# A hybrid decoder step: the first stage's products in plain float instead of high and low parts, and another order of ScalarE's work

## The chip, the core and the metric

The kernel runs on one core of a Trainium2 chip. The metric is the time on the device, in microseconds, from start to end of one execution. The core's engines (TensorE for matrix products, VectorE, ScalarE, GpSimd, and SyncE, which here only starts transfers) run side by side and wait for each other by semaphores. In the profile they are called PE (with its weight loads apart as PEld), DVE, ACT, POOL and SP.

## The reference

One inference step of one layer, for a prompt of 1024 tokens and 8 single sample tokens (1032 rows of 1024 numbers in all). Everything is float32.

```
proj = x @ w_in                                # (1032 x 1024) by (1024 x 5656)
z, xbc, dt, u_m, v_m, o_m, i, f = split(proj)  # z, v_m, o_m: by token;  xbc, u_m: by channel
xbc, u_c = silu(causal_conv(xbc)), silu(causal_conv(u_m))   # 4 taps along the tokens
y_s = SSD scan over chunks of 128 tokens (xbc, dt);   h_m = mLSTM scan (u_c, v_m, i, f)
mix = concat(rms_norm(y_s * silu(z)), sigmoid(o_m) * norm(h_m)) @ w_out
x1 = layer_norm(ALPHA * x + mix)
x2 = layer_norm(ALPHA * x1 + PEER(x1))         # top 16 of 16384 experts per head, 8 heads
```

Only the projection, the convolutions and the activations on its parts concern this case.

## The kernel before

The program has three parts, one behind the other, with a barrier of all engines between them: the first stage (the projection, convolutions and gate sums, lines 118 to 512), the scans, and the output product with PEER. The first stage leaves its results in HBM, and the scans load them from there, so no work of the scans overlaps it.

The first stage has three stretches on TensorE.

- **Rows.** 128 columns of weights (`wrow`) hold the gates. For each of the 8 blocks k of 128 input features, and each third of the tokens (344 of them), a product adds into PSUM banks 5 to 7 (L251). ScalarE copies the result out (L323), VectorE and ScalarE make the gates of it, and VectorE later the running sums and maxima (L462 to L483).
- **Channel tiles.** 20 tiles of 128 channels. A tile is three thirds of 344 tokens by 8 blocks k, thus 24 products (L272), into banks 0 to 2 for even tiles and 3 to 5 for odd ones; `q` is the tile's parity and every buffer of the stretch is there twice. ScalarE copies a tile out of PSUM (L339 to L341), stores the ends for the convolution state, waits until VectorE has done the four taps (L496, L498) and applies Silu (L347) and stores the tile. Only then does it come to the next tile's copies.
- **Token tiles.** 12 blocks of 256 columns. Each has 8 tiles of 128 tokens, with 8 products of 128x256 (L299), and one small tile for the 8 sample tokens (L304), whose four partial sums VectorE adds (L507). So there are 96 large tiles and 12 small ones. ScalarE evacuates each (L385, L390) and stores it. Six PSUM banks go round. Between them stand 16 products of PEER's query weights by its keys (L284), 8 matmuls of 128x128 each, on plain float operands.

Rows, channel tiles and large token tiles are computed with a high and a low part of each operand. The high part is the operand rounded to the type fp32r, the low part is the rest in the same type, and each product is three matmuls, high by high, high by low and low by high (`terms`). The parts of x are made by ScalarE (L320, the high part) and VectorE (L450, the low part) as x is loaded in 8 pieces, through six staging buffers. The parts of all weights are made by GpSimd (`split`, L420 and L422), one tile ahead at most. `wchh` and `wchl` in the profile are the two parts of channel weights, `wtkh` and `wtkl` those of token weights. The small tiles and the PEER products (`kyt`, `wqt`) use the operands as loaded.

Order is written out by hand. Each engine's queue is in program order, and an instruction whose semaphore is not there yet holds all behind it.

Of the kernel before, what the change touches and what calls it, by code (L numbers as in the profile page):

```python
# [79 lines left out]
def build(nc, a, o):  # L80
# [17 lines left out]
    with top:  # L98
# [19 lines left out]
        with ExitStack() as ctx:  # L118
# [32 lines left out]
            xst = [w[:, :, :].rearrange("p k n -> p (k n)")[:, 0:NTOK] for w in wtr] + [c[:, :] for c in cv]  # L151
            xst += [t2_all[:, :], mrun_all[:, :]]
            NX = len(xst)
            wrp = [w[:, :, 0:P] for w in wtk[0]]
            wrow = wqt[0][:, :].rearrange("p (k n) -> p k n", k=KD)
            wps = [c[:, 0:KD * NK] for c in cv]

            s_x = [sem(f"x_loaded{i}") for i in range(NX)]
            s_xh, s_xl = sem("x_high_part"), sem("x_split")
            s_wr, s_gb = sem("wrow_loaded"), sem("gate_bias_loaded")  # L160
            s_go = sem("split_go")
            s_rh, s_rp = sem("wrow_high_part"), sem("wrow_split")
            s_ch, s_cp = ([sem(f"chan_weights_{what}{i}") for i in range(2)] for what in ("high_part", "split"))
            s_th, s_tp = ([sem(f"tok_weights_{what}{i}") for i in range(2)] for what in ("high_part", "split"))
# [24 lines left out]
            with nc.Block() as block:  # L189
                @block.sync  # L190
                def _(sp):
                    sp.dma_start(wrow, a["w_row"]).then_inc(s_wr, 16)
                    for q in range(2):
                        sp.dma_start(wcr[q][:, :, :], a["w_ch"][q, :, :, :]).then_inc(s_w[q], 16)
                    for k in range(KD):
                        free(sp, s_xl, k - NX + 1)
                        sp.dma_start(xst[k % NX], a["x_t"][:, k, :]).then_inc(s_x[k % NX], 16)
# [14 lines left out]
                    sp.wait_ge(s_xl, KD)  # L212
                    def w_load(i, n):
                        q = n % 2
                        if isinstance(i, int) and (i, n) == (0, 0):
                            sp.wait_ge(s_rp, 1)
# [13 lines left out]
                    for i in steps(sp, NHC // 4):  # L230
                        for q in range(2):
                            tok_load(i, q)
                            w_load(i, 2 * q)
                            w_load(i, 2 * q + 1)
                    for i in steps(sp, NTB // 2, NHC // 4):
                        for q in range(2):
                            tok_load(i, q)

                @block.tensor
                def _(pe):  # L240
                    def terms(xs, ws):

                        return (xs[0], ws[0]), (xs[0], ws[1]), (xs[1], ws[0])

                    pe.wait_ge(s_rp, 1)

                    def row_terms(k, low):
                        for part in range(3):
                            for u, (x, w) in enumerate(terms((xh, xl), wrp)):
                                if (u == 2) == low:  # L250
                                    last = nc.tensor.matmul(PB[:, 5 + part, 0:TN], w[:, k, :], x[:, k, part * TN:(part + 1) * TN],  # L251
                                                            start=k == 0 and u == 0, stop=k == KD - 1 and u == 2)
                        return last

                    for k in range(KD + 1):
                        if k < KD:
                            pe.wait_ge(s_xh, k + 1)
                            row_terms(k, False)
                        if k:
                            pe.wait_ge(s_xl, k)  # L260
                            last = row_terms(k - 1, True)
                    last.then_inc(s_rw, 1)
                    for i in steps(pe, NCT // 2):
                        for q in range(2):
                            if isinstance(i, int) and q == 1:
                                pe.wait_ge(s_re, 1)
                            pe.wait_ge(s_cp[q], i + 1)
                            free(pe, s_ev[q], i)
                            for part in range(3):
                                for k in range(KD):  # L270
                                    for u, (x, w) in enumerate(terms((xh, xl), wch[q])):
                                        last = nc.tensor.matmul(PB[:, 3 * q + part, 0:TN], w[:, k, :], x[:, k, part * TN:(part + 1) * TN],  # L272
                                                                start=k == 0 and u == 0, stop=k == KD - 1 and u == 2)
# [14 lines left out]
                    def tok_tiles(i, with_products):  # L288
                        for u in range(18):
# [3 lines left out]
                            if t == NCH:  # L293
                                pe.wait_ge(s_tp[q], i + 1)
# [22 lines left out]
                def _(act):  # L317
                    for k in range(KD):
# [1999 lines left out]
```

## Time and profile before

| | |
|---|---|
| three runs, us | 3532.05 (median), 3519.77, 3536.51 |
| the profiled execution, us | 3519.66 |
| its span, first to last instruction, us | 3517.9 |
| mean granted TensorE clock | 0.957 of full |
| PE, DVE, ACT, POOL busy | 90%, 72%, 27%, 49% of the span |
| first stage, by TensorE | 9.6 to 599.5 us of the span |

Times of one instruction are from its start to its modelled end, and matmuls overlap. A matmul's cost in a stream is the distance from one start to the next, not its duration. In rows of a timeline several instructions alike are merged: `x16` are 16 of them, and the time is from the first's start to the last's end. A product on plain float operands shows as two matmul records and two weight loads: L840 (a product of the scans) has 8 matmuls in a chunk and 16 records.

A row of the windows view has the stretch (from:to in us), its length, then the busy time and (in brackets) the instructions of PE, PEld, DVE, ACT and POOL, and at the end the granted TensorE clock as a share of 2.4 GHz, the busy share of the DMA engines, and GB/s.

### The profile page before, as it was taken

The numbers are of one execution on the slowest core, as the hardware profiler recorded it, in microseconds if no ns is written. First come the engines' busy times: TensorE is split into PE (matmuls) and PEld (weight loads), VectorE is DVE, ScalarE is ACT, GpSimd is POOL, SyncE is SP. The second block draws the span as 40 slices with busy tenths as digits, with TensorE's granted clock in tenths as the row PEclk, the third lists the DMA queues.
The fourth block names the chain that finished last, engine by engine and source line by source line (L and its number), as shares of the span: only waits on it lengthen the run. The fifth ranks groups of instructions, "written<-read, shape, count | busy, mean of one in ns | idle before, by whom it ended". The sixth has DMA issues, their size and how long they took to land.

```text
span 3517.9 us, 45887 instructions
## 1 busy us (share of the span) xinstructions
PE 3159.4 (90%) x15111; PEld 2142.2 (61%) x15111; DVE 2543.4 (72%) x5323; ACT 966.6 (27%) x2280; POOL 1738.2 (49%) x1432
## 2 busy tenths in 40 slices
PE   8998998999788888888878666999999999999998
PEld 8998997878433332223234444777677767777764
DVE  6662001699586888888888995777777777777777
ACT  3112222566201111211148873111111111111111
POOL 2322221344125667766664455555555555565553
PEclk9999999899899999999989887999999999999999
DMA  3324432687857999999998999999999999999996
GB/s 110 92 82 160 161 140 93 225 295 272 313 163 253 361 345 356 362 332 341 360 332 325 338 349 364 381 394 392 392 391 398 395 376 382 397 394 389 391 378 242
DMA packets 393200, 1074.39 MB, mean 305 GB/s; under 512 B 56040, under 2 KB 158440, under 8 KB 385952
## 3 DMA queue, kind: packets, MB, share of 16 engines
q0 software_dynamic: 186624, 679.56, 51.5%
q1 hardware_dynamic: 144728, 308.27, 24.1%
q10 hardware_dynamic: 61640, 84.02, 6.6%
q8 instruction: 102, 1.67, 0.2%
q14 instruction: 106, 0.87, 0.1%
HBM read 978.52 MB, written 93.05 MB: 305 GB/s over the span
## 4 chain that ended last, share of the span: by engine, by line
PE 41%; DMA 11%; DVE 9%; issue 6%; POOL 4%; ACT 1%; POOLq 0%; ACTq 0%; DVEq 0%; another core or an unknown queue 0%; SPq 0%
PE PB L2138 17%; PE PB L2125 14%; DMA vbf<-in_peer_v,gixv 7%; PE PB L2165 3%; PE PB L2114 3%; DVE ub L1794 3%; PE PB L2101 2%; POOL ub L1524 2%; DMA x1d<-in_peer_u 2%; POOL vbf L1524 2%; DMA ub<-in_peer_u,gix 2%; PE PB L2209 1%; PE PB L2083 1%; DVE ohb L1741 1%; DVE oha L1739 0%
## 5 line engine op out<-in xcount | busy, mean ns | idle before, releaser
L1524 POOL DMA_INDIRECT ub<-in_peer_u,gix x640 | 692.0, 1081 | 639.8 <-DVE hid L1794 432.4
L2138 PE MATMUL PB<-vbd,wd 128*128 128x512 f32 x1536 | 685.3, 596 | 0.0
L2125 PE MATMUL PB<-xds,uts 128*128 128x384 f32 x3072 | 569.0, 340 | 0.0
L2125 PEld LDWEIGHTS PB<-xds,uts 128*128 128x128 f32 x3072 | 531.3, 189 | 0.5 <-issue 0.5
L1524 POOL DMA_INDIRECT vbf<-in_peer_v,gixv x300 | 339.7, 1132 | 279.6 <-PE PB L2165 133.1
L1524 POOL DMA_INDIRECT vbf<-in_peer_v,gix x340 | 396.9, 1167 | 163.1 <-issue 100.8
L2138 PEld LDWEIGHTS PB<-vbd,wd 128*128 128x128 f32 x1536 | 283.8, 191 | 309.9 <-issue 309.9
L2165 PE MATMUL PB<-vbf,dg 128*64 128x512 f32 x1200 | 327.1, 669 | 137.5 <-DMA vbf<-in_peer_v,gixv 130.3
L1755 DVE TENSOR_TENSOR uts<-PB,uts 128x512 fp32r<-128x512 f32 x256 | 176.0, 687 | 299.1 <-ACT uts L1971 291.5
L1794 DVE CUSTOM_DVE_ANT_0 ub<-ub,x1g 128x1024 f32<-128x1024 f32 x257 | 313.9, 1223 | 73.0 <-DMA ub<-in_peer_u,gix 60.8
L1971 ACT CAST uts<-PB 128x512 fp32r<-128x512 f32 x256 | 150.0, 586 | 641.2 <-PE PB L2114 619.3
L1794 DVE CUSTOM_DVE_ANT_0 ub<-ub,x1gb 128x1024 f32<-128x1024 f32 x256 | 311.5, 1217 | 3.2 <-DMA ub<-in_peer_u,gix 2.9
L2165 PEld LDWEIGHTS PB<-vbf,dg 128*64 128x64 f32 x1200 | 87.3, 148 | 324.8 <-issue 312.9
L1834 DVE SCALAR_TENSOR_TENSOR acc<-vbf,wg,acc 128x1024 f32<-128x1024 f32 x212 | 271.4, 1280 | 4.4 <-DMA vbf<-in_peer_v,gix 3.3
L2101 PE MATMUL PB<-wp,x1T 128*128 128x512 f32 x576 | 271.6, 615 | 1.2 <-ACT x1T L1923 1.2
L2083 PE MATMUL PB<-wo,mt 128*128 128x512 f32 x528 | 249.5, 618 | 10.9 <-DVE x L1585 6.2
L299 PE MATMUL PB<-wtkh,xh 128*128 128x256 f32 x768 | 219.6, 286 | 3.5 <-ACTq L393 3.5
L507 DVE TENSOR_REDUCE ssum<-smp 8x256 f32<-8x1024 f32 x12 | 23.9, 1994 | 268.0 <-ACT smp L390 268.0
L299 PE MATMUL PB<-wtkh,xl 128*128 128x256 f32 x768 | 217.1, 283 | 0.0
L299 PE MATMUL PB<-wtkl,xh 128*128 128x256 f32 x768 | 216.6, 282 | 0.0
L2101 PEld LDWEIGHTS PB<-wp,x1T 128*128 128x128 f32 x576 | 106.9, 195 | 162.1 <-issue 162.1
L2083 PEld LDWEIGHTS PB<-wo,mt 128*128 128x128 f32 x528 | 98.4, 195 | 163.5 <-issue 163.5
(398 smaller groups left out, 5304.9 us busy)
## 6 DMA issues: line engine op xcount, KB each, us to landing
vbd<-in_peer_v SPq DMA_DIRECT2D x128, 512.0 KB
x1d<-in_peer_u SPq DMA_DIRECT2D x96, 512.0 KB
gd_d<-stag ACTq DMA_DIRECT2D x12, 2048.0 KB
gbd<-gd_d SPq DMA_DIRECT2D x16, 1536.0 KB
ubd<-in_peer_u SPq DMA_DIRECT2D x32, 512.0 KB
wtr<-in_w_tok SPq DMA_DIRECT2D x12, 1024.0 KB, 6.7
tok_d<-stg ACTq DMA_DIRECT2D x96, 128.0 KB, 1.7
rb<-rows_d SPq DMA_DIRECT2D x8, 1536.0 KB, 9.3
```

The lines of the kernel that those rows point to most:

```text
L299: last = nc.tensor.matmul(PB[:, b, 0:TW], x[:, k, t * CH:(t + 1) * CH], w[:, k, :], start=k == 0 and v == 0, stop=k == KD - 1 and v == 2)
L1524: pool.indirect_dma_start(out=buf, out_offset=None, in_=a[table], in_offset=bass.IndirectOffsetOnAxis(ap=index, axis=0)).then_inc(done, 16)
L1755: V.tensor_tensor(uts[:, b % 2, 1, 4 * x:4 * x + 4, :].rearrange("p k e -> p (k e)"), PB[:, 7, :], uts[:, b % 2, 0, 4 * x:4 * x + 4, :].re ...
L1794: V.tensor_tensor_reduce(out=ub[:, t % NB, :], in0=ub[:, t % NB, :], in1=by, scale=1.0, scalar=0.0, op0=ALU.mult, op1=ALU.add, accum_out=i ...
L1834: V.scalar_tensor_tensor(y, vbf[:, v % NB, :], wg[:, hv % 2, col:col + 1], y, ALU.mult, ALU.add).then_inc(s["ax"], 1)
L1971: S.copy(uts[:, b % 2, 0, 4 * x:4 * x + 4, :].rearrange("p k e -> p (k e)"), PB[:, 7, :]).then_inc(s["utc"], 1)
L2083: last = T.matmul(PB[:, 2 + h, :], mt[:, m % 2, j % 4, :], wo[:, j, h * 512:(h + 1) * 512], start=j == 0, stop=j == 15)
L2101: last = T.matmul(PB[:, 4 + n, :].rearrange("p (h n) -> p h n", h=4), x1T[:, kk, :], wp[:, 4 * n:4 * n + 4, kk, :], start=kk == 0, stop=kk ...
L2114: last = T.transpose(PB[:, 7, j * P:(j + 1) * P], ubd[b % 4][:, (4 * x + j) * P:(4 * x + j + 1) * P], ident[:, :])
L2125: last = T.matmul(PB[:, 6, 0:TD], uts[:, b % 2, ul, k, :], xds[:, xl, k, :], start=(k, n) == (0, 0), stop=(k, n) == (KD - 1, 2))
L2138: last = T.matmul(PB[:, 2 * d + n, :], wd[:, b % 2, d * CH:(d + 1) * CH], vbd[b % 8][:, n * 512:(n + 1) * 512], start=b == 0, stop=b == NB ...
L2165: last = T.matmul(PB[64 * g:64 * g + 64, x, :], dg[:, n % 2, g, :], vbf[:, (v0 + g) % NB, x * 512:(x + 1) * 512], start=v0 % CH == 0, stop ...
```

## The change

The first stage takes plain float products: one matmul on x and on the weights as loaded, in place of three on their parts. The tensors of parts, the staging, the splits on ScalarE, VectorE and GpSimd, and their semaphores go. x is loaded into one tensor `xt`, ahead of the first channel weights. The weight buffers are free again when the product that read them is done, not when they are split. ScalarE's channel loop is written out, with the copies of tile n + 1 ahead of Silu of tile n. The activation of the sample tile's sum moves two tiles later.

```diff
-            xh, xl = (sb(n, [P, KD, NTOK], f32r) for n in ("xh", "xl"))
-            wch = [[sb(f"wch{part}{i}", [P, KD, P], f32r) for part in "hl"] for i in range(2)]
-            wtk = [[sb(f"wtk{part}{i}", [P, KD, TW], f32r) for part in "hl"] for i in range(2)]
+            xt = sb("xt", [P, KD, NTOK])
...
                     sp.dma_start(wrow, a["w_row"]).then_inc(s_wr, 16)
+                    for k in range(KD):
+                        sp.dma_start(xt[:, k, :], a["x_t"][:, k, :]).then_inc(s_x[k], 16)
                     for q in range(2):
                         sp.dma_start(wcr[q][:, :, :], a["w_ch"][q, :, :, :]).then_inc(s_w[q], 16)
-                    for k in range(KD):
-                        free(sp, s_xl, k - NX + 1)
-                        sp.dma_start(xst[k % NX], a["x_t"][:, k, :]).then_inc(s_x[k % NX], 16)
...
-                                sp.wait_ge(s_cp[q], i)
+                                sp.wait_ge(s_mm[q], i)
                                 sp.dma_start(wcr[q][:, :, :], a["w_ch"][2 * i + q, :, :, :]).then_inc(s_w[q], 16)
...
-                        free(sp, s_tp[q], i)
-                        if not isinstance(i, int):
-                            sp.wait_ge(s_sm[q], i)
+                        free(sp, s_tm[(2, 5)[q]], 3 * i - 1 + q)
                         sp.dma_start(wtr[q][:, :, :], a["w_tok"][2 * i + q, :, :, :]).then_inc(s_tw[q], 16)
...
-                            pe.wait_ge(s_cp[q], i + 1)
+                            pe.wait_ge(s_w[q], 16 * (i + 1))
                             free(pe, s_ev[q], i)
                             for part in range(3):
                                 for k in range(KD):
-                                    for u, (x, w) in enumerate(terms((xh, xl), wch[q])):
-                                        last = nc.tensor.matmul(PB[:, 3 * q + part, 0:TN], w[:, k, :], x[:, k, part * TN:(part + 1) * TN],
-                                                                start=k == 0 and u == 0, stop=k == KD - 1 and u == 2)
+                                    last = nc.tensor.matmul(PB[:, 3 * q + part, 0:TN], wcr[q][:, k, :], xt[:, k, part * TN:(part + 1) * TN],
+                                                            start=k == 0, stop=k == KD - 1)
...
-                                    for v, (x, w) in enumerate(terms((xh, xl), wtk[q])):
-                                        last = nc.tensor.matmul(PB[:, b, 0:TW], x[:, k, t * CH:(t + 1) * CH], w[:, k, :],
-                                                                start=k == 0 and v == 0, stop=k == KD - 1 and v == 2)
+                                    last = nc.tensor.matmul(PB[:, b, 0:TW], xt[:, k, t * CH:(t + 1) * CH], wtr[q][:, k, :],
+                                                            start=k == 0, stop=k == KD - 1)
...
-                    for k in range(KD):
-                        act.wait_ge(s_x[k % NX], 16 * (k // NX + 1))
-                        nc.scalar.copy(xh[:, k, :], xst[k % NX]).then_inc(s_xh, 1)
...
+                    for j in range(NCT):
+                        chan_in(j)
+                        if j:
+                            chan_out(j - 1)
+                    chan_out(NCT - 1)
...
-                            split(wch[q], wcr[q][:, :, :], s_ch[q], s_cp[q], i + 1)
...
-                            split(wtk[q], wtr[q][:, :, :], s_th[q], s_tp[q], i + 1)
...
-                    for k in range(KD):
-                        dve.wait_ge(s_xh, k + 1)
-                        nc.vector.tensor_tensor(xl[:, k, :], xst[k % NX], xh[:, k, :].bitcast(f32), ALU.subtract).then_inc(s_xl, 1)
```

`chan_in(j)` holds the three copies of tile j and its two stores of convolution state, with the waits as before; `chan_out(j)` holds the wait for the taps, Silu and the two stores of the tile.

SyncE at the start of the program. Before, the two first channel weights (`wcr`) go ahead of the eight pieces of x, which land in staging buffers:

```order
L192 DMA wqt<-in_w_row 128x1024
L194 DMA wcr<-in_w_ch 128x1024 x2
L197 DMA wtr<-in_x_t 128x1032 x2
L197 DMA cv<-in_x_t 128x1032 x2
L197 DMA t<-in_x_t 128x1032
L197 DMA mrun<-in_x_t 128x1032
L197 DMA wtr<-in_x_t 128x1032 x2
```

and now the pieces of x go first:

```order
L181 DMA wqt<-in_w_row 128x1024
L183 DMA xt<-in_x_t 128x1032 x8
L185 DMA wcr<-in_w_ch 128x1024 x2
L186 DMA xsm<-in_x_t 128x8x8
L187 DMA gb<-in_gate_b 16x4
```

The eight pieces have moved ahead of 1 MB of channel weights, and none waits for a staging buffer.

TensorE where the rows end and the first channel tile begins. Before, there are three matmuls to a product:

```order
L251 MATMUL PB<-xl,wtkh 128x344 x6
L272 MATMUL PB<-xh,wchh 128x344
L272 MATMUL PB<-xh,wchl 128x344
L272 MATMUL PB<-xl,wchh 128x344
L272 MATMUL PB<-xh,wchh 128x344
```

and now there is one, which makes 24 for the rows and 48 for the first two tiles, and 32 for four token tiles:

```order
L228 MATMUL PB<-xt,wqt 128x344 x24
L239 MATMUL PB<-xt,wcr 128x344 x48
...
L270 MATMUL PB<-wtr,xsm 8x256 x8
L265 MATMUL PB<-wtr,xt 128x256 x32
L251 MATMUL PB<-kyt,wqt 128x128 x8
```

The order of tiles is the same, and each product has become one matmul.

ScalarE in the first two channel tiles. Before, the copies of tile 0 (`xp<-PB`), its Silu (`cv<-cv`) and its store stand together:

```order
L339 COPY xp<-PB 128x688
L340 COPY xp<-PB 128x336
L341 COPY xps<-PB 128x8
L344 DMA out_conv_p<-xp 128x3
L345 DMA out_conv_s<-xps 128x24
L347 ACT_TABLE_LOAD
L347 ACTIVATE cv<-cv 128x1032
L349 DMA cht_d<-cv 128x8x128
L351 DMA chs_d<-cv 128x8
```

and now those of tile 1 come between:

```order
L303 COPY xp<-PB 128x688
L304 COPY xp<-PB 128x336
L305 COPY xps<-PB 128x8
L308 DMA out_conv_p<-xp 128x3
L309 DMA out_conv_s<-xps 128x24
L303 COPY xp<-PB 128x688
L304 COPY xp<-PB 128x336
L305 COPY xps<-PB 128x8
L308 DMA out_conv_p<-xp 128x3
L309 DMA out_conv_s<-xps 128x24
L315 ACT_TABLE_LOAD
L315 ACTIVATE cv<-cv 128x1032
```

Silu of tile 0 has moved behind three copies and two stores of tile 1, and so on for each tile.

## Rows read from the trace of the kernel before

**Rows 1.** Windows: rows, channel tiles, turn, token tiles (columns: see the profile section)

```profile
9.60:22.80 13.20, 13.16 (x72) 13.20 (x73) 11.03 (x8) 7.39 (x7) 3.63 (x3) 1.00 0.76 263
22.80:269.30 246.50, 231.91 (x1442) 229.32 (x1441) 171.23 (x204) 50.69 (x85) 74.15 (x38) 0.99 0.28 82
269.30:277.50 8.20, 2.06 (x18) 0.48 (x16) 8.16 (x3) 0.00 (x0) 8.12 (x3) 0.74 0.65 242
277.50:599.50 322.00, 318.46 (x2740) 309.60 (x2736) 30.92 (x21) 83.81 (x181) 70.25 (x22) 0.99 0.37 128
```

**Rows 2.** Groups of instructions, 0 to 600 us: busy us, mean ns, idle before

```profile
L299 PE MATMUL PB<-wtkh,xh 128*128 128x256 f32 x768 | 219.6, 286 | 3.5 <-ACTq L393 3.5
L272 PE MATMUL PB<-xh,wchh 128*128 128x344 f32 x480 | 155.7, 324 | 14.6 <-POOL wchl L422 13.7 <-ACT xps L341 0.9
```

**Rows 3.** Timeline, TensorE, channel and token tiles: start us, us, what

```profile
129.81 0.32 PE L272 MATMUL PB<-xl,wchh 128*128 128x344 f32 x1
...
134.06 0.32 PE L272 MATMUL PB<-xl,wchh 128*128 128x344 f32 x1
...
292.02 0.28 PE L299 MATMUL PB<-wtkl,xh 128*128 128x256 f32 x1
...
294.40 0.28 PE L299 MATMUL PB<-wtkh,xh 128*128 128x256 f32 x1
```

**Rows 4.** Timeline, TensorE, plain float products, each with its follower

```profile
723.78 3.75 PE L840 MATMUL PB<-cst,qT 128*128 128x257 f32 x16 [1.74 <-DVE ysb L1107]
727.37 1.90 PE L846 MATMUL PB<-v,L 128*128 128x257 f32 x8
729.20 2.00 PE L850 MATMUL PB<-v,kw 128*128 128x257 f32 x8
...
2499.69 5.32 PE L2138 MATMUL PB<-vbd,wd 128*128 128x512 f32 x12
2504.84 0.60 PE L2114 MATMUL PB<-ident,x1d 128*128 128x128 f32 x4
```

**Rows 5.** Windows over the two streams of rows 4

```profile
723.70:732.80 9.10, 9.02 (x40) 7.42 (x40) 8.44 (x10) 4.38 (x10) 3.38 (x1) 1.00 0.56 190
2499.70:2504.80 5.10, 5.10 (x14) 2.23 (x13) 3.11 (x6) 0.78 (x2) 3.53 (x4) 1.00 1.00 394
```

**Rows 6.** Timeline of the start: GpSimd, ScalarE, TensorE

```profile
4.55 1.04 POOL L420 CAST wtkh<-wqt 128x1024 fp32r<-128x1024 f32 x1 [3.06 <-DMA wqt<-in_w_row]
8.44 1.05 ACT L320 CAST xh<-wtr 128x1032 fp32r<-128x1032 f32 x1 [6.41 <-DMA wtr<-in_x_t]
10.06 0.49 PE L251 MATMUL PB<-xh,wtkl 128*128 128x344 f32 x1
10.35 0.49 PE L251 MATMUL PB<-xh,wtkh 128*128 128x344 f32 x1
...
13.98 0.33 PE L251 MATMUL PB<-xh,wtkh 128*128 128x344 f32 x1
```

**Rows 7.** Timeline, channel tiles: one tile on VectorE, and ScalarE's Silu behind it

```profile
231.33 0.81 DVE L496 TENSOR_SCALAR cv<-xp,cw 128x1024 f32<-128x1024 f32 x1 [3.58 <-ACT xps L341]
236.50 0.22 DVE L498 SCALAR_TENSOR_TENSOR cv<-xps,cw,cv 128x8 f32<-128x8 f32 x1
236.76 1.07 ACT L347 ACTIVATE cv<-cv 128x1032 f32<-128x1032 f32 x1 [5.46 <-DVE cv L498]
```

**Rows 8.** Timeline of the turn from channel to token tiles

```profile
275.69 1.90 PE L304 MATMUL PB<-wtr,xsm 128*8 128x256 f32 x16 [6.14 <-POOL wtkl L422]
277.51 0.58 PE L299 MATMUL PB<-wtkh,xh 128*128 128x256 f32 x1
...
280.03 0.31 PE L299 MATMUL PB<-wtkh,xl 128*128 128x256 f32 x1
...
280.79 0.73 ACT L339 COPY xp<-PB 128x688 f32<-128x688 f32 x1 [1.30 <-issue]
...
296.80 1.49 ACT L390 COPY smp<-PB 8x256 f32<-8x256 f32 x4 [7.52 <-issue]
```

More of the change, by code:

```diff
@@ L150, in build @@
             smp, ssum, xsm = sb("smp", [NSMP, 4, TW]), sb("ssum", [NSMP, TW]), sb("xsm", [P, KD, NSMP])
[L151 to L154, printed above, removed]
             wrow = wqt[0][:, :].rearrange("p (k n) -> p k n", k=KD)
             wps = [c[:, 0:KD * NK] for c in cv]
-            s_x = [sem(f"x_loaded{i}") for i in range(NX)]
-            s_xh, s_xl = sem("x_high_part"), sem("x_split")
+            s_x = [sem(f"x_loaded{i}") for i in range(KD)]
             s_wr, s_gb = sem("wrow_loaded"), sem("gate_bias_loaded")
[L161 to L164, printed above, removed]
             s_w = [sem(f"chan_weights_loaded{i}") for i in range(2)]
@@ L224, in tok_load @@
                     def tok_load(i, q):
[L225 to L227 removed]
+                        free(sp, s_tm[(2, 5)[q]], 3 * i - 1 + q)
                         sp.dma_start(wtr[q][:, :, :], a["w_tok"][2 * i + q, :, :, :]).then_inc(s_tw[q], 16)
[L230 removed]
+                    for i in range(NTB // 2):
                         for q in range(2):
                             tok_load(i, q)
[L233 to L237, printed above, removed]
+                            if i < NHC // 4:
+                                w_load(i, 2 * q)
+                                w_load(i, 2 * q + 1)
                 @block.tensor
                 def _(pe):
[L241 to L247, printed above, removed]
+                    pe.wait_ge(s_wr, 16)
+                    for k in range(KD):
+                        pe.wait_ge(s_x[k], 16)
                         for part in range(3):
[L249 to L261 removed]
+                            last = nc.tensor.matmul(PB[:, 5 + part, 0:TN], wrow[:, k, :], xt[:, k, part * TN:(part + 1) * TN],
+                                                    start=k == 0, stop=k == KD - 1)
                     last.then_inc(s_rw, 1)
@@ L297, in tok_tiles @@
                                 for k in range(KD):
[L298 to L300 removed]
+                                    last = nc.tensor.matmul(PB[:, b, 0:TW], xt[:, k, t * CH:(t + 1) * CH], wtr[q][:, k, :],
+                                                            start=k == 0, stop=k == KD - 1)
                             else:
@@ L415, in _ @@
                     pool.wait_ge(s_id, 1)
-                    def split(parts, src, half, done, n):
-                        pool.sem_inc(s_go, 1)
-                        nc.gpsimd.tensor_copy(parts[0][:, :, :], src).then_inc(half, 1)
-                        pool.wait_ge(half, n)
-                        nc.gpsimd.tensor_tensor(parts[1][:, :, :], src, parts[0][:, :, :].bitcast(f32), ALU.subtract).then_inc(done, 1)
-                    pool.wait_ge(s_wr, 16)
-                    split(wrp, wrow, s_rh, s_rp, 1)
-                    for i in steps(pool, NCT // 2):
-                        for q in range(2):
-                            pool.wait_ge(s_w[q], 16 * (i + 1))
-                            free(pool, s_mm[q], i)
-                            if isinstance(i, int) and q:
-                                pool.wait_ge(s_xl, KD)
-                            split(wch[q], wcr[q][:, :, :], s_ch[q], s_cp[q], i + 1)
-                    for i in steps(pool, NTB // 2):
-                        for q in range(2):
-                            pool.wait_ge(s_tw[q], 16 * (i + 1))
-                            free(pool, s_tm[(2, 5)[q]], 3 * i - 1 + q)
-                            split(wtk[q], wtr[q][:, :, :], s_th[q], s_tp[q], i + 1)
                 @block.vector
```

49 lines of the change are left out of this document (25 added, 24 removed).

## The prediction, made before the changed kernel ran

> **What bounds the kernel now.** I first read the windows view over the first stage, because the change touches nothing behind it and a barrier stands between. The reader is to see in [rows 1] that TensorE is busy in 231.9 of 246.5 us of the channel tiles and in 318.5 of 322.0 us of the token tiles. VectorE comes close only in the channel tiles (171.2 us), GpSimd and ScalarE nowhere. So in this stage TensorE sets the pace, and what the change does to TensorE is the main term.
>
> Second, the groups of instructions tell what TensorE waits for: 14.6 us in the channel tiles, 13.7 of them for the low parts that GpSimd makes, and 3.5 us in the token tiles for ScalarE's queue [rows 2]. The 20 channel tiles wait for no copy of ScalarE's but once (0.9 us). The order of ScalarE's work, which the change turns round, is thus no bound before.
>
> Third, I read the distances between matmul starts from the timeline, since durations overlap. From the row at 129.81 to the row at 134.06 there are 27 steps between matmuls of 344 columns on parts: 4.25 / 27 = 0.157 us each. From 292.02 to 294.40 there are 20 steps of 256 columns: 0.119 us [rows 3]. A product is three of these: 0.472 us and 0.357 us.
>
> **What a plain float product costs.** The trace of before has them in other shapes. Each is two records: L840 has 8 matmuls in a chunk's code (4 heads by 2) and 16 in the row [rows 4]. Sixteen records of 257 columns take 727.37 - 723.78 = 3.59 us, 0.2244 each; eight more take 729.20 - 727.37 = 1.83 us, 0.2288 each. Twelve of 512 columns take 2504.84 - 2499.69 = 5.15 us, 0.4292 each [rows 4]. The granted clock was 1.00 in both stretches, that is 2.4 GHz [rows 5], so these are full-speed prices: 0.84 to 0.89 ns a column and record, against 0.46 on parts. Two records at that price are dearer than three on parts. That is the argument in one line.
>
> For 344 columns no row exists. Between the 257- and the 512-column rows the slope is (0.4292 - 0.2244) / 255 = 0.803 ns a column, which gives 0.2244 + 87 x 0.000803 = 0.2943 us a record, 0.589 us a product. For 256 columns I take the 257-column row as it is, 0.449 us a product.
>
> Lower bound: the 512-column row by column alone, 0.838 ns, gives 0.2882 and 0.2145 us a record. Upper bound: the dearer 257-column row by column, 0.890 ns, gives 0.3062 and 0.2279 us. A still higher one: a float record costs just two matmuls on parts, 0.315 and 0.238 us. I take the middle, since 257 columns is nearest to both shapes.
>
> Here the Trainium skill has a rule. FP8 and Floating Point Precision, section TensorE Precision Notes, says that true FP32 makes four passes through the array; TensorE: Matmul & The Clock Gate, section Back-to-back issue gap, gives a warm gap of N/2.4 + 2.5 ns. An estimate from them, with two passes in a record, is 429.2 ns at 512 columns, which the trace matches (429.2), but 216.7 at 257 columns, where the trace has 224.4 to 228.8. By the pages the whole sum below would come out some 18 us lower; where they and the row differ I go by the row.
>
> **The change part by part**, on TensorE's line of time:
>
> 1. Start. Now the first product waits for x, 1 MB of channel weights ahead of it, and then for ScalarE's cast: 9.6 us. The row weights had landed at 4.55 and x at 8.44, with three pieces of about 0.5 MB between, so 1.30 us a piece [rows 6]. With x ahead of the channel weights, and no cast, the first product starts at 4.55 + 1.30 = 5.9 us. That is -3.7. The next pieces come every 1.30 us and three products last 1.77, so TensorE does not wait for them; the first channel weights land at 5.9 + 8 x 1.30 = 16.3, before they are wanted. If the pieces came at half that pace, the rows would end 4 us later.
> 2. Rows: 24 products x 0.589 = 14.1 us. At the start the clock is at its lower level: starts stand 0.29 us apart at 10.06 and reach 0.16 from 13.98 on [rows 6], about 4.3 us at half pace, which cost 2.2. So 16.3 us in place of 13.2 [rows 1]: +3.1.
> 3. Channel tiles: 20 x 24 x 0.589 = 282.7 us in place of 246.5: +36.2. Here all 14.6 us of waits are taken as gone, and no new one as come. A tile lasts 14.1 us on TensorE. VectorE's taps, with no split beside them, last 5.4 us (231.33 to 236.72) and Silu 1.07 [rows 7]. Moving the copies of tile n + 1 ahead of Silu n makes Silu n wait for the product of tile n + 1, but the copies of n + 2 need only that the taps of n are done, and the next taps in that buffer come 14 us later. On ScalarE the Silu and two stores of tile n queue behind the waiting copies; VectorE waits for those stores only two tiles on. The weights load, 512 KB, has a whole tile to land. I cost the reorder at nothing; its cover is 14.1 us against about 8 us for copy, taps and Silu. Were it uncovered, the channel stretch would show PE idle before ScalarE's copies.
> 4. The turn: 8.2 us, in which TensorE waited 6.1 for GpSimd's split of the first token weights [rows 1, 8]. There remains the small tile itself, about 1.1 us at full clock: -7.1.
> 5. Token tiles: 96 x 8 x 0.449 = 344.7 us, where the three parts took 2304 x 0.119 = 274.2. The other 322.0 - 274.2 = 47.8 us are PEER products, small tiles and seams, which stay. I take off 3.5 of waiting for ScalarE [rows 2] and 1.1 of slow clock after the turn (12 starts at 0.21 from 277.51 to 280.03 [rows 8]): 43.2 stay. 387.9 in place of 322.0: +65.9. Each weights load has nine tiles to land in.
> 6. What VectorE, ScalarE and GpSimd no longer do lies beside TensorE's work and counts only through the waits above. The PEER products, ScalarE's evacuations and the stage's end stay.
>
> Sum: -3.7 + 3.1 + 36.2 - 7.1 + 65.9 = +94.4 us. The profiled execution took 3519.66 us and would become 3614.1. It was the fastest of those shown; against the median of the three, 3532.05, the sum is 3626, and that is what I forecast.
>
> **The bounds.** There are 1008 records of 344 columns and 1536 of 256. Lower: 1008 x 6.1 ns + 1536 x 9.9 ns = 21 us less, +73. Upper: 1008 x 11.9 + 1536 x 3.5 = 17 us more, +112. With the three executions' own spread (-12, +4) and a few us for the start, the forecast's range is 3592 to 3650.
>
> **The rivals.**
>
> A. Two for three: a float record at 344 and 256 columns costs what one on parts costs. Then the stage has 2544 records instead of 3816, and they take 1008 x 0.157 + 1536 x 0.119 = 341 us in place of the 641 of my sum: 300 us less than I sum, -206 against before, 3326 us. For it: three matmuls become two records, and the weight loads fall by a third. Against it: the 257-column rows, 0.224 to 0.229 where parts took 0.119 for 256, in a stretch at full clock. It decides from 0.739 ns a column and record on (the 94 us over 1008 x 344 + 1536 x 256 = 740,000 columns, 0.127 ns, below my mean of 0.866); below that price the kernel gets no slower. No row is below 0.838. Chance 3%.
>
> B. A float record costs two on parts (0.315, 0.238 us). What speaks for it is that parts show 12 to 14 ns a matmul over their columns at 2.4 GHz, at both widths, while 512-column float rows show only 2.5. Then 1008 x 20.4 + 1536 x 13.6 ns = 41 us more, +136, 3668 us. The 257-column row speaks against the full size. Chance 8%.
>
> C. A new wait at the turn. TensorE now comes to the token tiles at once, while ScalarE still has copies, taps, Silu and the gate rows' stores ahead: before, it reached its first token copy 16 us after it had begun the last channel copy (280.79 and 296.80 [rows 8]). TensorE has six banks: one small tile, five of 3.6 us and a PEER product, about 20.8 us after the turn, and ScalarE frees the first at 16 + 1.5. If ScalarE were 5 us later, the wait would be some 2 us: 3628, within the range. Chance 10%.
>
> D. TensorE falls to 1.2 GHz in the long float stretches, and parts of them cost double. Each 100 us of my sum that fall so take 100 us more. The clock was 1.00 in both float streams [rows 5], and TensorE will have fewer pauses than now. One tenth of the 641 us would give +64, 3690 us. Chance 3%.
>
> E. The first stage is hidden, or its gains matter more than its products: all waits I count are 14.6 + 3.5 + 6.1 + 3.7 us, so no reading of them pays for 130 us of dearer products. A version in which the products cost so little more that it ends even is A's border; I give 2% to a result within 0.5%.
>
> **How the numbers follow.** The forecast with C in it has 84%, B 8%, A 3%, D 3%, even 2%. What this kernel's measurement can tell from no change is about 0.5%, 18 us. Faster 0.03, same 0.02, slower 0.95. The range, 3592 to 3652, holds the forecast's bounds and leaves out B, D, A and the even case.
>
> **What would show each step.** In the changed profile, plain float matmuls of 344 columns, twice 504 records, starting 0.294 us apart, and of 256 columns, 1536 records, 0.224 apart; the first at 5.9 us; the last channel product near 305 us and the last token product near 694; a channel tile every 14.1 us, with no wait before TensorE's products for weights or copies; VectorE's taps at 1.28 us each throughout; GpSimd empty. The second and third parts of the program take as long as before. A price below 0.74 ns a column, gaps before the products, or a granted clock below 0.95 in the stage would make the prediction wrong.

## The result, and the profile after

| | before | changed |
|---|---|---|
| median of 4 runs, us | 3525.91 | 3602.27 |
| lowest and highest, us | 3506.06, 3536.51 | 3590.97, 3607.69 |
| profiled execution, us (span) | 3519.66 (3517.9) | 3598.85 (3597.1) |

The changed kernel is slower: ratio 1.0219, 95% interval 1.0164 to 1.0274. The forecast was 3626 us, with a range of 3592 to 3652. The direction and the range held, the range near its lower end. The middle was 24 us too high. Of these, 6 are the median of the kernel before, taken as 3532.05 then and 3525.91 with a fourth run; the other 18 lie between the sum of 94 us and the 76 us by which the medians differ. The profiled executions differ by 79.

The windows view of the changed kernel over the same stretches as [rows 1], and one over all that follows:

```profile
6.10:21.90 15.80, 15.78 (x48) 10.26 (x49) 0.00 (x0) 0.00 (x0) 0.00 (x0) 1.00 0.73 274
21.90:299.60 277.70, 277.70 (x961) 182.21 (x959) 122.13 (x206) 50.58 (x85) 0.00 (x0) 1.00 0.27 82
299.60:300.60 1.00, 1.00 (x17) 0.34 (x16) 0.00 (x0) 0.86 (x2) 0.00 (x0) 1.00 0.00 0
300.60:673.90 373.30, 373.30 (x1972) 324.38 (x1968) 28.28 (x20) 82.76 (x179) 0.00 (x0) 1.00 0.32 110
673.90:3597.10 2923.20, 2603.46 (x10848) 1590.96 (x10847) 2322.68 (x5084) 822.35 (x2006) 1587.23 (x1360) 0.95 0.92 344
```

From the first channel tile to the end of the stage, 652 us, TensorE is busy without a gap; GpSimd does nothing in the stage. The stage ends at 673.9 in place of 599.5, 74.4 us later. What follows takes 2923.2 us, where before had 3517.9 - 599.5 = 2918.4. Those 5 us are less than the executions of one kernel differ by, so the stage is the whole effect.

The groups of the changed kernel (0 to 700 us) that answer to [rows 2]:

```profile
L265 PE MATMUL PB<-wtr,xt 128*128 128x256 f32 x1536 | 336.1, 380 | 0.0
L239 PE MATMUL PB<-xt,wcr 128*128 128x344 f32 x960 | 277.8, 452 | 0.0
L303 ACT COPY xp<-PB 128x688 f32<-128x688 f32 x20 | 14.7, 733 | 205.8 <-PE PB L239 205.8
```

Two records a product, as many as forecast, with no idle time before them. ScalarE's copies, which before waited only 1.8 us for TensorE (the rest of their 28.9 us was issue), now wait 205.8 us for it: in the channel tiles everything else is hidden behind TensorE.

TensorE's timeline from the channel tiles to the first token tiles, for the prices (answers to [rows 3, 8]):

```profile
299.63 1.05 PE L270 MATMUL PB<-wtr,xsm 128*8 128x256 f32 x16
300.62 14.08 PE L265 MATMUL PB<-wtr,xt 128*128 128x256 f32 x64
314.53 1.95 PE L251 MATMUL PB<-kyt,wqt 128*128 128x128 f32 x16
```

A 256-column record costs (314.53 - 300.62) / 64 = 0.2173 us, and one of 344 columns 277.7 / 960 = 0.2893 us. The 0.2173 is a mean that holds one longer step: the second of the 64 records starts at 300.94, 0.32 us after the first, and the other 63 steps take (314.53 - 300.94) / 63 = 0.2157 us each.

One tile of the changed kernel on ScalarE, in place of the last of [rows 7]:

```profile
216.46 0.73 ACT L303 COPY xp<-PB 128x688 f32<-128x688 f32 x1 [10.77 <-PE PB L239]
218.54 1.06 ACT L315 ACTIVATE cv<-cv 128x1032 f32<-128x1032 f32 x1 [0.93 <-ACT xps L305]
```

ScalarE idles 10.8 us before this tile's copies, and Silu of the tile before follows them within 1 us.

### The profile page after: what moved, and what is told of

It reads as the page before. It is cut to its first block, busy times and chain, and to the rows that moved or that the text cites. A ratio compares the mean times of both kernels' runs of the same rounds, so it can differ in the third digit from the quotient of the medians.

```text
span 3597.1 us, 42900 instructions
## 1 busy us (share of the span) xinstructions
PE 3271.2 (91%) x13839; PEld 2108.2 (59%) x13839; DVE 2473.5 (69%) x5315; ACT 957.8 (27%) x2272; POOL 1587.9 (44%) x1366
## 4 chain that ended last, share of the span: by engine, by line
PE 40%; DMA 14%; DVE 7%; issue 6%; POOL 4%; ACT 1%; POOLq 0%; DVEq 0%; SPq 0%; ACTq 0%
PE PB L2088 17%; PE PB L2075 13%; DMA vbf<-in_peer_v,gixv 8%; DMA x1d<-in_peer_u 4%; PE PB L2115 3%; PE PB L2064 3%; DMA ub<-in_peer_u,gix 2%; DVE ub L1744 2%; POOL ub L1474 2%; PE PB L2051 2%; POOL vbf L1474 2%; PE PB L2159 1%; PE PB L2033 1%; DVE ohb L1691 1%; DMA gd_d<-stag 0%
## 5 line engine op out<-in xcount | busy, mean ns | idle before, releaser
L2115 PE MATMUL PB<-vbf,dg 128*64 128x512 f32 x1200 | 339.4, 691 | 134.0 <-DMA vbf<-in_peer_v,gixv 127.5
L265 PE MATMUL PB<-wtr,xt 128*128 128x256 f32 x1536 | 336.1, 380 | 0.0
L265 PEld LDWEIGHTS PB<-wtr,xt 128*128 128x128 f32 x1536 | 290.2, 190 | 43.8 <-issue 5.2
L239 PE MATMUL PB<-xt,wcr 128*128 128x344 f32 x960 | 277.8, 452 | 0.0
L239 PEld LDWEIGHTS PB<-xt,wcr 128*128 128x128 f32 x960 | 182.4, 190 | 95.2
```

Source lines behind the costliest of these rows:

```text
L239: last = nc.tensor.matmul(PB[:, 3 * q + part, 0:TN], wcr[q][:, k, :], xt[:, k, part * TN:(part + 1) * TN], start=k == 0, stop=k == KD - 1)
L265: last = nc.tensor.matmul(PB[:, b, 0:TW], xt[:, k, t * CH:(t + 1) * CH], wtr[q][:, k, :], start=k == 0, stop=k == KD - 1)
L2115: last = T.matmul(PB[64 * g:64 * g + 64, x, :], dg[:, n % 2, g, :], vbf[:, (v0 + g) % NB, x * 512:(x + 1) * 512], start=v0 % CH == 0, stop ...
```

## The experiments

Times of the stage are read from TensorE's records in one profile each; ratios are against runs of the kernel before on the same chip. In the same stretches as above (start, rows, channel tiles, turn, token tiles), in us:

| | start | rows | channel | turn | token | stage ends | ratio (95%) |
|---|---|---|---|---|---|---|---|
| before | 9.6 | 13.2 | 246.5 | 8.2 | 322.0 | 599.5 | 1 |
| changed | 6.1 | 15.8 | 277.7 | 1.0 | 373.3 | 673.9 | 1.0219 (1.0164 to 1.0274) |
| e1, old order of ScalarE | 5.8 | 16.6 | 277.7 | 1.0 | 373.3 | 674.4 | 1.0183 (1.0157 to 1.0208) |
| e5, product form alone | 9.5 | 15.8 | 277.6 | 1.0 | 379.0 | 682.9 | 1.0249 (1.0211 to 1.0288) |
| e2, ScalarE's order alone | 9.5 | 12.9 | 232.5 | 1.0 | 322.2 | 578.1 | 0.9943 (0.9918 to 0.9968) |
| e3, and token weights early | 9.5 | 13.4 | 232.8 | 1.0 | 319.5 | 576.2 | 0.9928 (0.9904 to 0.9951) |
| e6, and x ahead | 8.2 | 13.2 | 234.5 | 1.0 | 318.2 | 575.1 | 0.9922 (0.9897 to 0.9946) |

**e1: ScalarE's reorder undone in the changed kernel.**

```diff
-                    for j in range(NCT):
-                        chan_in(j)
-                        if j:
-                            chan_out(j - 1)
-                    chan_out(NCT - 1)
+                    for i in steps(act, NCT // 2):
+                        for q in range(2):
+                            ...          # copies, stores, Silu, store of tile 2i + q, as before
```

> The changed kernel with one part undone: ScalarE's channel loop in the old order (copies, taps, Silu, store of tile n, then tile n + 1). Theory 1 (with plain products a tile lasts 13.9 us on TensorE and ScalarE's chain of copies, taps, Silu and issues about 10, so the order is worth nothing): the stage ends where the changed kernel's does, at 673.9 us within 1 us, and the time is within 0.3% of the changed kernel's. Rival (the reorder is what keeps TensorE from waiting in the changed kernel): waits before the channel products come back, 1 to 2 us a pair of tiles, and the stage ends 10 to 20 us later.

Theory 1 held: channel and token tiles take the same to 0.1 us, the stage ends 0.5 us later, and the intervals of the two ratios overlap. With plain products the order of ScalarE's work is worth nothing.

**e2: the reorder alone, products on parts.** The edit is e1's read backwards, in the kernel before.

> The kernel before with one part of the change alone: ScalarE's channel loop in the new order, products on parts as they were. Theory 1, as my prediction had it (the order of ScalarE's work is no bound; TensorE waits for GpSimd's splits only): the channel tiles take 246.5 us as before. Theory 2 (GpSimd waited for weights, the weights for SyncE, and SyncE for the taps, whose copies ScalarE made late because it was held by Silu; so the chain copy, taps, Silu paces the stage at 24.5 us a pair of tiles against 22.7 of products): the pairs fall to about 22.7 to 23 us, the channel tiles to some 230 us, and the kernel is 10 to 17 us faster than before.

Theory 2 held, and my prediction's reading fell. The channel tiles take 14.0 us less, and the turn goes too, 7.2 us, which I had not expected here, so the stage ends 21.4 us earlier and the ratio makes it 20 us, where 10 to 17 were expected. The first token weights are asked for as soon as SyncE leaves the channel loop, and that also waits for the taps. The waits of this run's stage (who, for whom, us, times, longest):

```profile
ACT xp L340 <- PE PB L272: 149.4, 19, 10.1
PE PB L272 <- POOL wchl L433: 3.6, 2, 2.0
```

In the kernel before, these two waits (there at L339 and L422) stood at 1.8 us (once) and 13.7 us (8 times). The circle that held TensorE shows in the trace of before, in order of time:

```profile
205.67 0.73 ACT L339 COPY xp<-PB 128x688 f32<-128x688 f32 x1 [1.30 <-issue]
212.27 1.07 ACT L347 ACTIVATE cv<-cv 128x1032 f32<-128x1032 f32 x1 [5.46 <-DVE cv L498]
212.40 0.33 SPq L209 DMA_DIRECT2D cw<-in_conv_w  x1
213.77 0.86 SPq L205 DMA_DIRECT2D wcr<-in_w_ch  x2
215.06 0.73 ACT L339 COPY xp<-PB 128x688 f32<-128x688 f32 x1 [1.72 <-issue]
218.05 1.61 POOL L420 CAST wchh<-wcr 128x1024 fp32r<-128x1024 f32 x1 [15.99 <-DMA wcr<-in_w_ch]
227.79 1.07 ACT L347 ACTIVATE cv<-cv 128x1032 f32<-128x1032 f32 x1 [11.59 <-DVE cv L498]
230.16 0.73 ACT L339 COPY xp<-PB 128x688 f32<-128x688 f32 x1 [1.30 <-issue]
```

From 205.67 to 230.16 is a pair of tiles, 24.49 us, while its products take 144 x 0.157 = 22.7. ScalarE's copies wait for TensorE only once in the stretch (1.8 us); they follow Silu of the tile before. Silu waits for the taps, SyncE goes on to the next weights when the taps are done (212.40, 213.77), and GpSimd splits when these land (218.05). Beside the splits the taps are slow: the last one lasts 3.46 us, where one with no split beside it (L498 at 210.81) lasts 1.28:

```profile
219.71 3.46 DVE L498 SCALAR_TENSOR_TENSOR cv<-xp,cw,cv 128x1024 f32<-128x1024 f32 x1
219.73 2.35 POOL L422 TENSOR_TENSOR wchl<-wcr,wchh 128x1024 fp32r<-128x1024 f32 x1
```

**e5: the product form alone.** One plain product on the high parts, both parts still made and waited for; the low part is left out of what is computed.

```diff
-                        return (xs[0], ws[0]), (xs[0], ws[1]), (xs[1], ws[0])
+                        return ((xs[0], ws[0]),)
...
                                     for u, (x, w) in enumerate(terms((xh, xl), wch[q])):
-                                        last = nc.tensor.matmul(PB[:, 3 * q + part, 0:TN], w[:, k, :], x[:, k, part * TN:(part + 1) * TN],
-                                                                start=k == 0 and u == 0, stop=k == KD - 1 and u == 2)
+                                        last = nc.tensor.matmul(PB[:, 3 * q + part, 0:TN], w[:, k, :].bitcast(f32), x[:, k, part * TN:(part + 1) * TN].bitcast(f32),
+                                                                start=k == 0, stop=k == KD - 1)
```

> The kernel before with the product form alone changed: one plain float product in place of three, while both parts of x and of the weights are still made and waited for (only the high part is used, so the low part is left out of what is computed). ScalarE's order is the old one. If the price of the product is all that the change costs, and a tile of 13.9 us on TensorE hides ScalarE's chain and GpSimd's splits (24.5 us a pair): channel tiles about 278 to 280 us, token tiles about 373 to 376, and the kernel some 80 to 88 us slower than before, a little more than the changed kernel, which also lost the late start and the pause at the turn. Rival (making the parts also costs TensorE something, by VectorE's port or by SBUF): records above 0.289 and 0.217 us, or waits in the channel tiles, and over 90 us.

The first expectation held, with a token stretch of 379.0 us in place of 373 to 376: +83.4 us at the stage's end. The channel tiles cost 277.6 us with splits and slow taps beside them and 277.7 without, so removing the splits gave TensorE nothing once products are plain. What the changed kernel has over this run is the earlier start (3.4 us) and 5.7 us in the token tiles. Of these, 3.3 are one wait for ScalarE to free a bank; the other 2.4 were not followed up.

**m1: streams of products with nothing to wait for**, added at the end of TensorE's first stage.

```diff
+                    def stream(plain, n, apart, bank):
+                        for k in range(24):
+                            w, x = wtk[0][0][:, k % KD, 0:P], xh[:, k % KD, 0:n]
+                            if plain:
+                                w, x = w.bitcast(f32), x.bitcast(f32)
+                            nc.tensor.matmul(PB[:, bank, 0:n], w, x, start=apart or k == 0, stop=apart or k == 23)
...
```

> The kernel before, with streams of 24 products added at the end of TensorE's first stage, on one engine with nothing to wait for: plain float products of 256, 257, 258, 344, 384 and 512 columns, all 24 adding into one bank; then 257 and 256 columns with every product started and stopped apart; then the same on fp32r operands. What they compute is not used. Theory 1 (a float record costs two columns a clock plus a fixed 2.5 to 4 ns; the 257-column row of before was dear for a reason of its own): 0.217 us a record at 256, 0.289 at 344, 0.323 at 384, 0.429 at 512, and 257 dearer than both neighbours. Theory 2 (the scans' 257-column products were dear because each is started and stopped by itself, in another bank and behind waits): 257 and 258 in one bank cost 0.217 to 0.218 as 256 does, and the apart streams 0.224 or more. Theory 3 (the price is set by what else reads SBUF at that time, since VectorE and GpSimd were busy in the scans): all streams are cheap, apart or not. On parts I expect 0.119 at 256, 0.157 at 344 and 0.178 at 384, as in the trace of before.

Rows cut from the middle of the streams of 256, 257, 344 and 512 columns, plain, and of 256 and 344 on parts, from six narrow windows (a merged row keeps the shape of its first record):

```profile
601.80 8.37 PE L322 MATMUL PB<-xh,wtkh 128*128 128x256 f32 x38
611.73 6.45 PE L322 MATMUL PB<-xh,wtkh 128*128 128x257 f32 x29
632.72 9.71 PE L322 MATMUL PB<-xh,wtkh 128*128 128x344 f32 x33
664.50 13.90 PE L322 MATMUL PB<-xh,wtkh 128*128 128x512 f32 x32
702.98 2.79 PE L322 MATMUL PB<-xh,wtkh 128*128 128x256 f32 x22
709.24 2.55 PE L322 MATMUL PB<-xh,wtkh 128*128 128x344 f32 x15
```

Less one record's duration (0.380, 0.380, 0.453, 0.593, 0.28, 0.32) and by one less than their count: plain 0.2159, 0.2168, 0.2893, 0.4293; on parts 0.120 and 0.159. The prices at 256 and 344 are theory 1's. The price at 257 is not dear, one bank or apart (0.2165), so theories 1 and 2 are both wrong about the scans' row. Where the texts on record say "two columns a clock", two clocks a column is meant: at 2.4 GHz the 512 columns take 1024 clocks, 0.4267 us, and the record 0.0026 more.

**m2: change of bank, an odd start, small widths.** The same with other arguments.

```diff
+                            w, x = wtk[0][0][:, k % KD, 0:P], xh[:, k % KD, lo:lo + n]
...
+                            nc.tensor.matmul(PB[:, 6 + k // group % banks, 0:n], w, x, start=k % group == 0, stop=k % group == group - 1)
```

> The kernel before with other streams of 24 products at the same quiet place, all on one pair of PSUM banks; what they compute is not used. In this order: plain, 257 columns, one bank; the same with the moving operand starting one element later; every product started and stopped in the other of two banks; a change of bank every two products; 256 columns in alternating banks; then plain 128, 96 and 64 columns in one bank; then on parts (fp32r) 128, 96, 64 columns, and 344 in alternating banks. The first stream should repeat 0.217 us a record. Theory 2 (a change of bank is what made the 257-column records of the scans dear, 0.224 in groups of four records and 0.229 in groups of two, which is 25 to 30 ns a change): 0.229 in the third and fifth streams, 0.224 in the fourth. Theory 3 (the other engines at work in the scans, or an operand that starts at an odd element): the third to fifth stay at 0.217, and if it is the odd start the second shows 0.224 or more. For the small widths: if a record on plain floats costs two columns a clock and 2.5 ns and one on parts costs one column a clock and some 13 ns, a plain product and three on parts cost alike near 90 columns, unless weight loads bound both from 128 columns down; then every record costs the same there and the plain product, with two records for three, is the cheaper.

Rows from the streams: one bank, odd start, another bank each time, another every second time, all 257 columns; then a plain stream of 96 columns or fewer and one on parts:

```profile
604.22 7.96 PE L322 MATMUL PB<-xh,wtkh 128*128 128x257 f32 x36
614.19 8.18 PE L322 MATMUL PB<-xh,wtkh 128*128 128x257 f32 x37
624.81 8.39 PE L322 MATMUL PB<-xh,wtkh 128*128 128x257 f32 x38
635.21 7.96 PE L322 MATMUL PB<-xh,wtkh 128*128 128x257 f32 x36
...
665.33 3.93 PE L322 MATMUL PB<-xh,wtkh 128*128 128x96 f32 x34
...
673.24 1.94 PE L322 MATMUL PB<-xh,wtkh 128*128 128x128 f32 x16
```

By the same reckoning the first four give 0.2165 to 0.2167 us. Neither bank nor start explains the row. At 128 columns and fewer a record costs about 0.11 us in either form (3.65 / 33, 1.66 / 15).

**m3: other engines at work beside the streams.** The streams of 257 and 512 columns five times, with 16 additions of 1024 columns on VectorE, 8 on GpSimd, 24 copies of 344 columns from PSUM on ScalarE, 24 additions of 512 columns from PSUM on VectorE, and the last three kinds together.

```diff
+                    for ph in range(5):
+                        pe.sem_inc(s_m[ph], 1)
+                        for n in (257, 512):
+                            for k in range(24):
+                                last = nc.tensor.matmul(PB[:, 6, 0:n], ...)      # plain, one bank
```

> The kernel before, and at the end of TensorE's first stage five times 24 plain float products of 257 columns and 24 of 512, each time with other engines set to work beside them: VectorE adding two SBUF operands; GpSimd adding two SBUF operands; ScalarE copying from a PSUM bank; VectorE adding a PSUM bank and an SBUF operand; the last with GpSimd and ScalarE as well. What all this computes is not used. In the scans of before, 257-column records cost 0.224 to 0.229 us and 512-column ones about 0.449, against 0.2166 and 0.4293 in a quiet stream. Theory 3 (work of the other engines on SBUF or PSUM slows TensorE's plain products by about 4%): at least one of the five stretches, above all the last, shows 0.224 or more at 257 columns. Rival (it is in the scans' own operands or waits): all five show 0.217 and 0.429, and what made the row of before dear stays open.

The fifth stretch on TensorE and what ran beside it:

```profile
706.73 11.41 ACT L209 COPY t<-PB 128x344 f32<-128x344 f32 x24 [50.57 <-PEq L344]
706.75 17.37 DVE L205 TENSOR_TENSOR xp<-PB,wtr 128x512 f32<-128x512 f32 x24 [13.63 <-PEq L344]
706.79 19.45 POOL L207 TENSOR_TENSOR xp<-wtr 128x1024 f32<-128x1024 f32 x8 [73.73 <-PEq L344]
718.63 4.71 PE L347 MATMUL PB<-xh,wtkh 128*128 128x257 f32 x21
```

(4.71 - 0.38) / 20 = 0.2165 us with VectorE and GpSimd at work: the rival held.

**The scans' rows read record by record.** What made them dear needs no new run: narrower windows on the trace of before show it. Of the sixteen records of [rows 4] the first stands alone, the other fifteen follow, then the eight of L846; the last line is the weight load of the next group:

```profile
723.78 0.48 PE L840 MATMUL PB<-cst,qT 128*128 128x257 f32 x1 [1.74 <-DVE ysb L1107]
724.11 3.42 PE L840 MATMUL PB<-cst,qT 128*128 128x257 f32 x15
727.37 1.90 PE L846 MATMUL PB<-v,L 128*128 128x257 f32 x8
729.20 1.60 PEld L850 LDWEIGHTS PB<-v,kw 128*128 128x128 f32 x8 [0.33 <-ACT nx L979]
```

The first record comes behind a wait for VectorE, and the step from it to the second is 724.11 - 723.78 = 0.33 us. The fifteen steps from the second record to L846 take 3.26 / 15 = 0.2173 us each. Inside L846's eight records a step takes (1.90 - 0.38) / 7 = 0.2171 us, and the step to L850 takes 0.31 us (from 728.89 to 729.20), because L850 waits for ScalarE (`nx`). So 0.2244 and 0.2288 us are means of the same 0.217 and one longer step. The "about 0.449" at 512 columns, in m3's expectation, has the same origin: four records of L827 start at 717.21, 717.70, 718.12 and 718.55, the first step 0.49 us, the next two 0.42 and 0.43. Nor did transfers matter:

```profile
724.20:727.10 2.90, 2.90 (x15) 2.53 (x14) 2.90 (x3) 0.00 (x0) 0.00 (x0) 1.00 1.06 373
```

The 0.217 us hold with VectorE busy all the time and 373 GB/s moving. m1 to m3 looked for a dear kind of record, and there was none.

**e3 and e6: towards a version that beats both.** e3 adds to e2 the first two token weights loaded behind the first channel pair; e6 adds to e3 the first two channel weights behind the sixth piece of x.

```diff
+                        if isinstance(i, int):
+                            sp.wait_ge(s_xl, KD)
+                            for q in range(2):
+                                sp.dma_start(wtr[q][:, :, :], a["w_tok"][q, :, :, :]).then_inc(s_tw[q], 16)
...
                     def tok_load(i, q):
+                        if isinstance(i, int):
+                            return
```

> The run with products on parts and the new order of ScalarE, and the first two token weights loaded behind the first channel pair in SyncE's queue instead of after the last, so that GpSimd splits them before TensorE is done with the channel tiles. If the turn of 8.2 us is a late load and split: TensorE goes on without a pause, 7 us more are gained and 1 us of slow clock behind it, and the kernel is 18 to 25 us faster than before (about 0.6%). Rival (GpSimd's splits of 2048 columns run beside VectorE's last taps and delay them, and ScalarE with them, so that TensorE runs out of banks a little later): the turn goes but a wait of some us comes at the seventh token tile.

> A version meant to beat both: products on parts, ScalarE's new order, the first token weights loaded early, and the first six pieces of x loaded ahead of the first two channel weights. Against the run with the first three of these (stage over at 576.3 us): TensorE starts at 7.0 us in place of 9.5, and the stage ends 2 to 3 us earlier if the channel weights are split in time. Rival: the split of the first channel weights is done only after the rows, near 20 us, and the gain is lost again. The total is 20 to 28 us under before, 0.6 to 0.8%; the further 2.5 us can be read only from the stage's end, not from the total.

The turn was gone with e2 already, so e3 gained 1.9 us more by the stage's end. e6 starts at 8.2 us, where 7.0 was expected: TensorE's first product waits until then for GpSimd's split of the row weights, a wait I had not seen behind x. Its stage ends 1.1 us before e3's, not 2 to 3. Between e2, e3 and e6 the ratios can't tell. Each beats the kernel before by 0.6 to 0.8%, with an interval that leaves out 1, and e6, at 0.9922, is by the two ratios 0.9922 / 1.0219 = 0.971 of the changed kernel (the two were not run side by side).

## Why the prediction was right, and where it was not

- **Start, rows, turn.** Forecast -3.7, +3.1, -7.1; measured -3.5, +2.6, -7.2. In the rows the half pace is shown by the starts, 0.29 us apart, alone: the profile's granted clock reads 1.00 there, so "the clock is at its lower level" was argued.
- **Two plain records cost more than three on parts.** Right, and the whole of the result: e5, with this alone, is +83 us. Per product it is 0.579 against 0.472 us at 344 columns, and 0.435 against 0.357 at 256.
- **The size of a plain record.** This is the step that was mis-sized. I took "the 257-column row as it is" for 256 columns and the slope from there for 344, 0.2244 and 0.2943 us. They cost 0.2173 and 0.2893. That is 1536 x 7.1 ns = 10.9 us in the token tiles and 1008 x 5.0 ns = 5.0 us in rows and channel tiles; the seams of the token tiles, 39.5 us instead of the 43.2 I kept, make 3.7 more. Together 19.6 of the 20.0 us between 94.4 and 74.4. The slip was in reading the row: I divided the whole distance of a short group behind a wait by its count. Its first step is 0.33 us and the other fifteen 0.217, which is the price that the token tiles and the quiet streams show too.
- **What the Trainium skill gave.** The four passes that it states for true FP32 (FP8 and Floating Point Precision, TensorE Precision Notes) and its warm gap of N/2.4 + 2.5 ns (TensorE: Matmul & The Clock Gate, Back-to-back issue gap) make an estimate, with two passes in a record, of 0.2158 us at 256 and 0.2892 at 344 columns. m1's trace agrees to 0.1 ns (0.2159 and 0.2893). By this estimate the sum would have been 18 us lower, +76. I set it aside because the 257-column row seemed to contradict it, and the row did not.
- **The range.** It held by its lower side. The lower bound, +73, priced records by the 512-column row (0.2882 and 0.2145 us), a long group with no wait before it, and the stage came out at +74.4.
- **The channel tiles lose all their waits.** Right: 277.7 us are 960 records of 0.2893 us and nothing else.
- **The order of ScalarE's work.** "Thus no bound before" was wrong; that it costs and gives nothing under plain products was right (e1). In the kernel before it was worth 21 us (e2), where I had counted on nothing. I read who released TensorE (GpSimd) and stopped; GpSimd's own idle time, 16 us a pair on the weights, led on to SyncE, the taps, and Silu. That the sum took no harm from it was luck in part: a tile of 13.9 us on TensorE is longer than the 12.2 of that circle, which I had not seen. So the new order gains 21 us while products are on parts, and behind plain products it gains nothing. Against e2's stage (578.1) the changed kernel's (673.9) is 95.8 us longer.
- **Rivals.** A (two for three): no, 0.289 and 0.217. B (two records on parts' price): no. C (a wait at the turn): no, TensorE has no gap there. D (slow clock): no, the granted clock was 1.00 in the stage. E (the stage hidden, or even): no, the stage's +74.4 is nearly the whole difference.

## What to carry to other kernels

Price a product form by records times their distance in an undisturbed stream, at its own width, before counting matmuls: one plain float product took two records, each with two clocks a column and 2.5 ns, and one on parts took three, each with one clock a column and about 13 ns, so three were cheaper at 256 and 344 columns though plain looks like a third of the work. At 128 columns and fewer, where each record costs 0.11 us, the plain product should be the cheaper (0.22 against 0.33 us, worked out from m2, not tried in a kernel).

Before you divide a group's distance by its count, look at its first and last step. A short group behind a wait can have a longer first step (0.33 us against 0.217 here), and sixteen records are too few to hide it: it makes 7 ns a record, and 11 us when 1536 records are priced by it.

Follow a wait around its circle: the engine that released the bound one may itself idle for a load that a queue held back for a third. Take the parts of a change apart; here the good part alone beats the kernel before.

## What the runs showed of the hardware that was not expected

- A record on parts (fp32r) costs 12 to 16 ns over its columns at 2.4 GHz, at 256 as at 344 columns (0.120, 0.159), a plain one only 2.5 (0.2159 at 256, 0.4293 at 512).
- The first step of a plain group was some 0.1 us longer where its first weight load began together with its first matmul: 0.33 against 0.217 us at 257 columns (L840, both at 723.78), 0.53 against 0.43 at 512 (L834, both at 720.07; the next matmuls at 720.60 and 721.03). In L846, whose load began at 727.15 and the matmul at 727.37, the first step is not longer (0.21). That the load's time is the cause was not tried.
- TensorE's clock fell while it was busy without a gap. The windows of m2 over its streams of 128 columns and fewer, up to where the clock fell, and over the rest, which is the end of the 64-column stream on parts and then the last stream, 344 columns on parts:

```profile
655.50:672.00 16.50, 16.50 (x149) 16.48 (x149) 0.00 (x0) 0.00 (x0) 0.00 (x0) 1.00 0.01 2
672.00:678.00 6.00, 6.00 (x53) 6.00 (x52) 0.00 (x0) 0.00 (x0) 0.00 (x0) 0.93 0.00 0
678.50:688.00 9.50, 9.50 (x40) 9.50 (x40) 0.00 (x0) 0.00 (x0) 0.00 (x0) 0.53 0.00 0
```

The granted clock was 2.4 GHz during 149 records of 128 columns and fewer, began to fall at 677, within the stream of 64 columns, and was mostly at its lower level, 1.2 GHz, in the last 9.5 us, until it rose again near the end of the 344-column stream. Before it fell, TensorE had run streams of 128, 96 and 64 columns back to back, with a weight load for each record. Which of these counts was not tried.
